# Hybrid attention layer with SwiGLU FFN: the branch joins move to the down matmuls two passes ahead, and the FFN weight loads are ordered ten attention steps later

**Trace summary.** The page is one execution under the profiler, slowest core; times in us unless marked ns, Lnnn a source line. Parts: engine busy times, 40 slices in busy tenths (PEclk is TensorE's granted clock), DMA queues, the critical chain, the costliest instruction groups (busy, mean ns, idle before and its releaser), DMA issues.

```text
span 4101.3 us, 94501 instructions; the slowest of 8 cores (4046.0 to 4101.3 us)
## 1 busy us (share of the span) xinstructions
PE 3629.1 (88%) x29344; PEld 2461.7 (60%) x29344; DVE 2063.4 (50%) x6509; ACT 2027.6 (49%) x4486; POOL 898.2 (22%) x1519
## 2 busy tenths in 40 slices
PE   3788888889888977869999999999999999999999
PEld 1455555555555554546666666666666666666666
DVE  2577888888777866733333333233333333333332
ACT  2477777777777766633324333333333324333332
POOL 3333322321111100021213122121211213122120
PEclk9899999999999986679999999999999999999999
DMA  7889977887777666341212112121221212112120
GB/s 225 158 204 229 221 203 198 208 210 195 187 194 192 182 208 200 112 146 48 79 43 76 51 59 68 43 84 43 63 64 46 82 43 72 55 58 69 43 63 21
DMA packets 428360, 486.61 MB, mean 119 GB/s; under 512 B 119264, under 2 KB 327904, under 8 KB 425184
## 3 DMA queue, kind: packets, MB, share of 16 engines
q1 hardware_dynamic: 427872, 480.58, 43.0%
HBM read 320.40 MB, written 160.07 MB: 117 GB/s over the span
## 4 chain that ended last, share of the span: by engine, by line
PE 61%; issue 10%; DMA 8%; POOL 6%; DVE 6%; SPq 4%; ACT 4%; DVEq 0%; POOLq 0%; ACTq 0%
PE pg L1126 18%; PE pm L1140 15%; PE sps L645 6%; PE mm L254 6%; PE pm L1108 5%; PE tpf L660 4%; POOL uo L1272 3%; DMA qkt<-ob 3%; PE pv L678 2%; PE mm L259 2%; DVE ssb L711 2%; DMA vsc<-vp 1%; DVE PT L721 1%; ACT sg L1220 1%; POOL cst L1241 1%
## 5 line engine op out<-in xcount | busy, mean ns | idle before, releaser
L739 ACT ACTIVATE P<-ssb,usb 128x256 bf16<-128x256 f32 (+1 forms) x2048 | 866.8, 490 | 336.6 <-DVE usb L711 332.8
L1126 PE MATMUL pg<-h2T,Wg 128*128 128x256 bf16 x5632 | 763.4, 281 | 26.7 <-DVE actT L1362 25.4
L1126 PE MATMUL pg<-h2T,Wu 128*128 128x256 bf16 x5632 | 749.2, 277 | 0.0
L1220 ACT ACTIVATE sg<-pg 128x256 f32<-128x256 f32 x704 | 258.1, 380 | 988.6 <-PE pg L1126 935.5
L1362 DVE TENSOR_TENSOR actT<-pg,sg 128x256 bf16<-128x256 f32 x704 | 291.4, 418 | 856.6 <-ACT sg L1220 848.1
L711 DVE CUSTOM_DVE_ANT_0 ssb<-sps,mka 128x256 f32<-128x256 f32 (+1 forms) x1536 | 545.3, 406 | 301.4 <-PE sps L645 246.8
L1126 PEld LDWEIGHTS pg<-h2T,Wg 128*128 128x128 bf16 x5632 | 557.6, 100 | 130.3 <-issue 41.8
L1140 PE MATMUL pm<-Wd,actT 128*128 128x512 bf16 x2816 | 618.1, 379 | 0.0
L1126 PEld LDWEIGHTS pg<-h2T,Wu 128*128 128x128 bf16 x5632 | 560.9, 100 | 76.3
L1306 DVE TENSOR_TENSOR x<-pm,x 128x512 f32<-128x512 f32 x256 | 177.0, 691 | 604.5 <-PE pm L1140 504.3
L1140 PEld LDWEIGHTS pm<-Wd,actT 128*128 128x128 bf16 x2816 | 273.8, 98 | 318.5
(11 more groups left out here) (87 smaller groups left out, 3789.2 us busy)
## 6 DMA issues: line engine op xcount, KB each, us to landing
ublk<-usb SPq DMA_DIRECT2D x128, 264.0 KB, 4.7
udil<-usb SPq DMA_DIRECT2D x128, 264.0 KB, 6.4
uo<-ublk SPq DMA_DIRECT2D x64, 528.0 KB, 4.5
uo<-udil SPq DMA_DIRECT2D x64, 528.0 KB, 5.9
xt<-x SPq DMA_DIRECT2D x64, 512.0 KB, 7.3
x<-x SPq DMA_DIRECT2D x64, 512.0 KB, 3.9
y<-x SPq DMA_DIRECT2D x64, 512.0 KB, 2.9
qkt<-ob SPq DMA_DIRECT2D x208, 128.0 KB, 5.9
```

The source lines that it names most:

```text
L739: ins = act.activation(out=at["P"][J % 3][:, t, lo:256], in_=at["ssb"][(2 * J + pair) % 3][:, t % 2, lo:256], func=AF.Exp, scale=-1.0, bia ...
L1126: ins = pe.matmul(pg[n % NPG][:, w, :], lhsT=W[:, k, f * 128:(f + 1) * 128], rhs=h2T[R % 2][:, k, :], start=(k == 0), stop=(k == 7))
L1220: act.activation(out=sg[n % 2][:], in_=pg[n % NPG][:, 0, :], func=AF.Silu).then_inc(s_sg, 1)
```

**Timings so far.**

| what | value |
|---|---|
| time, median of 3 | 4104.35 us (4101.35 to 4371.83) |
| profiled execution, its own time | 4102.4 us |
| span of the profiled core (6); all cores | 4101.3 us; 4046.0 to 4101.3 us |
| PE / PEld / DVE / ACT / POOL busy | 88% / 60% / 50% / 49% / 22% |
| PE busy and granted clock, 2000 to 2500 us (FFN) | 471.92 of 500 us, 0.97 |
| the same, 2500 to 3000, 3000 to 3500, 3500 to 4000 us | 471.94, 471.85, 471.84 us; 0.97 each |
| PE busy and granted clock, 1450 to 1500 us (mixer) | 42.28 of 50 us, 0.97 |
| the same, 1500 to 1550 us | 25.13 of 50 us, 0.55 |
| DMA share and rate, 1530 to 1540 us | 1.01, 414 GB/s |
| square of 512 columns, ACT, with its accumulator read | 630 + 186 ns |
| square of 1024 columns, ACT, with its accumulator read | 1048 + 193 ns |
| silu (sg), ACT; its product (actT), DVE | 380; 418 ns |
| weighting of one branch (uo L1272), POOL | 1243 ns |

**Reference program.**

```python
for l in range(DEPTH):                               # DEPTH = 1
    h = rmsnorm(x, g_attn[l])
    proj = einsum('bsd,de->bse', h, w_in[l]) + b_in[l]
    qa, ka, va, qb, kb, vb = split(proj)
    oa = sliding_window_sink_gqa(qa, ka, va, sinks[l])   # window 128, 8 heads, 2 kv heads
    ob = dilated_mixture(qb, kb, vb, rel_table)      # three branches (128,1), (512,4), (2048,16),
                                                     # merged by their softmax denominators
    mixed = concat([rmsnorm(oa, g_out_a[l]), rmsnorm(ob, g_out_b[l])])
    x = x + einsum('bse,ed->bsd', mixed, w_o[l])
    h = rmsnorm(x, g_ffn[l])
    act = silu(einsum('bsd,df->bsf', h, w_gate[l])) * einsum('bsd,df->bsf', h, w_up[l])   # D_FF = 2816
    x = x + einsum('bsf,fd->bsd', act, w_down[l])
return rmsnorm(x, g_final)
```

**Patch.** The table AHEAD is kept, as FIRST, for pass 0 alone. From pass 1 on, the joins of the tiles of pass R+1 up to ju have been done in pass R-1: JOIN puts jm, je, jp, jr and ju of tiles 2R+4 and 2R+5 into slots 22 to 25. The pieces that remain for pass R+1 start with js in slot 1 (before: slot 6), the transposes mT stand in slots 7 and 9 (before: 11 and 13), proj in 10 and 12 (before: 13 and 17), and h2T in 16 and 19 (before: 19 and 22). DVE and POOL now take pieces in slots 22 to 25 too. In the mixer, SyncE goes through the orders of ten more attention steps (30 events) before it waits for the last projections and casts and orders the loads of Wo, Wg and Wu.

```diff
--- before.py
+++ after.py
@@ -899,6 +899,8 @@
         weights = ffn_weights()
         d_w = sems("c_early_weights_loaded", 2)
         d_wo = sem("c_wo_loaded")
+        n_early = n_proj + 3 * 10
+        sp_program(events[n_proj:n_early])
         for s_, v_ in [(s_mm, NG * NT), (s_ve, 8 * NT), (s_ce, 8 * NT), (s_ro, 6 * NT), (s_wc, NJW), (s_hT, NTT),
                        (d_wbo[0], 16 * (NJW // 2)), (d_wbo[1], 16 * (NJW // 2))] + [
                            (d_vp[i], 16 * len(range(i, NTT, NVP))) for i in range(NVP)] + [
@@ -910,7 +912,11 @@
                 rows = slice(k0 * 128, (k0 + 2) * 128)
                 sp.dma_start(out=W[:, k0:k0 + 2, :],
                              in_=src[rows, :].rearrange("(k p) c -> p k c", p=128)).then_inc(d_w[j], 16)
-        run(events[n_proj:])
+        sp_program(events[n_early:])
+        pe_program(events[n_proj:])
+        act_program(events[n_proj:])
+        pool_program(events[n_proj:])
+        dve_program(events[n_proj:])
         at_stack.close()
         ps_stack.close()
         done = [(s_exp, 2 * NJ), (s_pv, NJ), (s_evb, NJ), (s_max, 4 * NJ), (s_cp, NJ)]
@@ -997,12 +1003,18 @@
 
 
 
-            AHEAD = {0: [("jm", 0)], 1: [("je", 0), ("jm", 1)], 2: [("jp", 0), ("je", 1)], 3: [("jr", 0), ("jp", 1)],
+            FIRST = {0: [("jm", 0)], 1: [("je", 0), ("jm", 1)], 2: [("jp", 0), ("je", 1)], 3: [("jr", 0), ("jp", 1)],
                      4: [("ju", 0), ("jr", 1)], 6: [("js", 0), ("ju", 1)], 7: [("sq", 0)],
                      8: [("root", 0), ("js", 1)], 9: [("mx", 0), ("sq", 1)], 10: [("root", 1)],
                      11: [("mT", 0), ("mx", 1)], 13: [("proj", 0), ("mT", 1)], 15: [("sq2", 0)],
                      16: [("root2", 0)], 17: [("h2", 0), ("proj", 1)], 19: [("h2T", 0), ("sq2", 1)],
                      20: [("root2", 1)], 21: [("h2", 1)], 22: [("h2T", 1)]}
+            AHEAD = {1: [("js", 0)], 2: [("sq", 0), ("js", 1)], 3: [("root", 0), ("sq", 1)], 4: [("mx", 0), ("root", 1)],
+                     5: [("mx", 1)], 7: [("mT", 0)], 9: [("mT", 1)], 10: [("proj", 0)], 12: [("sq2", 0), ("proj", 1)],
+                     13: [("root2", 0)], 14: [("h2", 0), ("sq2", 1)], 15: [("root2", 1)], 16: [("h2T", 0), ("h2", 1)],
+                     19: [("h2T", 1)]}
+            JOIN = {22: [("jm", 0), ("jm", 1), ("je", 0), ("je", 1)], 23: [("jp", 0), ("jp", 1), ("jr", 0), ("jr", 1)],
+                    24: [("ju", 0)], 25: [("ju", 1)]}
             BEHIND = {0: [("zsq", 0)], 1: [("zroot", 0), ("zsq", 1)], 2: [("y", 0), ("zroot", 1)], 3: [("y", 1)]}
 
             def steps(f, R):
@@ -1011,7 +1023,9 @@
                 if R >= 1:
                     out += [(s, 2 * R - 2 + tt) for s, tt in BEHIND.get(f, [])]
                 if R + 1 < NR:
-                    out += [(s, 2 * R + 2 + tt) for s, tt in AHEAD.get(f, [])]
+                    out += [(s, 2 * R + 2 + tt) for s, tt in (AHEAD if R else FIRST).get(f, [])]
+                if R + 2 < NR:
+                    out += [(s, 2 * R + 4 + tt) for s, tt in JOIN.get(f, [])]
                 return out
 
             def first_steps():
@@ -1294,7 +1308,7 @@
                 for s, t in first_steps():
                     pool_stage(s, t)
                 for R in range(NR):
-                    for f in range(22):
+                    for f in range(26):
                         for s, t in steps(f, R):
                             pool_stage(s, t)
                 for s, t in last_steps():
@@ -1366,6 +1380,8 @@
                 for t in (2 * R, 2 * R + 1):
                     for half in range(2):
                         dve_add_x1(t, g_down(t, half), half)
+                        for s, t2 in steps(22 + 2 * (t % 2) + half, R):
+                            dve_stage(s, t2)
 
             def dve_program():
                 dve.wait_ge(d_const, 48)
```

**Effect.** New time over old: 0.962, so faster.

The changed kernel took 3923.3 us in the profiled execution and 3965.4 us in another (4095 to 4104 us for the kernel before beside it). The ratio to the kernel before, from these two, is 0.962, 95% interval 0.9495 to 0.9744. Some executions of both kernels are longer because one die runs at a lower clock; they are left out, but the one of 3965.4 us still has a little of it (granted clocks of 0.941 to 0.950 on one die and 0.956 to 0.962 on the other, whose slowest core took 3918.1 us).

A forecast was written before the change was run, and what follows sets the result against it. TensorE sets the FFN stage's pace and stops once a pass for mx. From 4104 us, 150 us for the stop and its low clock and 5 us for the weight orders give 3949, so 3950 us, range 3918 to 4005.

The forecast's parts named there:

- The wait vanishes: FFN stage, TensorE before the transposes mT: the once-a-pass wait for mx should vanish in the 30 passes using the new table.
- The clock is part of the price: FFN stage after the stop for mx: slow matmuls cost another 1.4 us a pass, on top of 4.3 us standing still.
- 5 us a pass, 150 in all: FFN stage: gain taken as 5 us a pass, 150 us, below the ceiling because some small waits may appear.
- the ceiling of 4.3 + 1.4 = 5.7 us: FFN stage: most a pass can gain, stop plus low clock; 30 x 5.7 = 171 us over the passes.
- mx is ready 13 us into the pass: Gate/up slots: durations from js on sum to first-tile mx at about 13 us; TensorE wants it at 14.0 us.
- The way to no gain: Slots 0 to 3: js and squares collide with the final norm, mx 4 us late; about 4100 us; within 2%: 0.08.
- What made the join long: Gate/up slots: longest part of the chain to mx, down to GpSimd's 1.24 us weightings, moves out under the down groups.
- The weight orders bring 5 us: Mixer: ordering the weight loads ten attention steps later counts as about 5 us.
- the mixer's stall under the burst of weight loads moves rather than ends: Mixer: the burst's 24 us stop of the attention steps keeps its size, with a wide unit's key load right behind it.

**Why the prediction was right.**

The main cause, as measured: TensorE stopped once a pass for the scaled mixer output mx, because the join of the branches that feeds it (for the two tiles of a pass: minima, two exponentials, reciprocals, six weightings) was woven into the slots of the silus. Moving the join alone under the down matmuls, with every other slot and the weight orders as they were, brought the FFN stage, from the first to the last gate/up matmul, from 2284.3 to 2094.8 us; the whole change has 2103.8 us.

- **The wait vanishes.** The prediction said that the stop before the transposes of mx (mT) would go. It went from 3.2 us a pass (79.9 us in 25 waits) to 0.2 us (6.1 us in 27 waits). It comes back when the distance is taken away: the changed kernel with its first transposes two slots earlier has a stage longer by 152.5 us.
- **The clock is part of the price.** The prediction added 1.4 us of slow matmuls to 4.3 us of standing still. That the clock adds to the price is right: with the first transposes two slots earlier a wait of 3.7 us cost 5.1 us a pass, and the kernel took 4072.1 us; the stop alone, 30 x 3.7 = 111 us on 3923.3, would have given 4034. The 4.3 us were read as one stop for mx, though the waits of the kernel before have 83.1 / 26 = 3.2 us for it and 3.4 us at most. The rest is the 0.8 us for a PSUM buffer within the twelve groups before the stop, and 0.3 us by which their end was put too early besides.
- **5 us a pass, 150 in all.** Measured: 180.5 / 30 = 6.0 us. This term was undersized. The 5 us kept something back for small new waits, of which only 0.2 us came. Even the ceiling of 4.3 + 1.4 = 5.7 us, read from one pass, was low, because the slow stretch after the stop varies: two groups took 4.38 us after the stop that was read and 5.96 us after the next. In the trace of the kernel before the low clock costs 1.7 us in 23 of these 30 passes and 3.4 us in the other seven, 2.1 us on average.
- **mx is ready 13 us into the pass.** It came at 14.1 us (2940.54 - 2926.47), just when TensorE wanted it. The prediction's sum of the work from js (scaling and adding up the branches) to mx had left out a load of ScalarE's function table, 1.28 us at the head of every pass, that the first silu waits for (2928.51 to 2929.79 us). The margin that the sum gave, 1 us, was in truth none, and TensorE waits 0.2 us; the forecast time hardly depended on it. With only the joins moved, js in its old slot 6, behind the final norm, and the transposes in slot 11, there was no pause and the stage was 9 us shorter than with the whole change.
- **The way to no gain.** The prediction feared that js and the squares would collide with the final norm of the pass before and make mx 4 us late. They do share the queues (VectorE runs the final norm's 1.27 us piece from 2934.28 us, between the pieces of the two tiles), but mx was 0.2 us late.
- **What made the join long.** The prediction named GpSimd's weightings alone. They are a part of it (VectorE idled 2.0 us for the first tile's), but it missed the four loads of ScalarE's function table in each pass, two for each exponential, since a silu stood between them. Moving one exponential by one slot in the kernel before, with nothing else changed, took the stage to 2155.8 us, 128.5 us less. Transposes three slots later, with the join untouched, took it to 2173.7 us, and then TensorE waited for PSUM buffers (51.0 us in 1800 us, 105 waits) because silus and products stood in the queues behind the join. On the loads, the Trainium skill (ScalarE: Activation LUTs, What ACT_TABLE_LOAD costs) states about 1283 ns for one, plus a drain of about 1380 ns; the trace agrees with the first (1.28 us) and shows no such drain here: the accumulator read ends at 2953.82, the load starts at 2953.84 and the exponential at 2955.13 us, 1.3 us in all.
- **The weight orders bring 5 us.** Alone, in the kernel before, they gave a ratio of 0.999 (0.9942 to 1.0039): no effect that can be measured, and 5 us lie within that interval. That the mixer's stall under the burst of weight loads moves rather than ends was right: the chain of waits has one piece of 23.0 to 25.2 us there (two cores), before 24.2, now at the keys of the next wide attention unit, whose load is ordered right behind the weights. The Trainium skill (DMA: Bandwidth & Descriptors, Queues, rings and completion order) says that each DMA engine consumes the descriptors of a ring in their order; the trace is in line with it: the keys' load was ordered by 1539.9 us, the DMA share is 1.00 to 1.04 from 1530 to 1560 us, and TensorE's wait for the keys ends at 1565.2 us.

In the total the gain of the FFN stage was taken 30 us too small, and the 5 us for the orders do not show: the first gate/up group starts at 1789.5 us before and at 1791.0 us after. The 3950 us forecast were 27 us above the 3923.3 measured, which is near the lower end of the range of 3918 to 4005 us. That 3950 us lies between the two executions behind the ratio (3923.3 and 3965.4 us) is luck, since the stage was forecast 30 us too long.

**What to carry to other kernels.**

Where one engine streams and the others feed it through in-order queues, look at what stands between two pieces of the feeding stream, function-table loads among them: here moving the exponential of one tile next to that of the other was worth 128.5 us, without any new overlap. Count the distance from the start of a side chain to its consumer in time, and leave a margin: a sum that left 1 us, less than a slot of 1.75 us, left none in the trace. A stop of 3.7 us that lowered TensorE's clock cost 1.4 times its length here. The burst of weight loads in the shared order queue was not made cheaper by ordering it ten attention steps later.

**What was not expected of the hardware.**

The clock falls after some stops and not after others. From 2970 to 2974 us TensorE of the kernel before stands for 3.2 us, and the granted clock of that stretch is 0.89. After the stop the windows view (columns as above) has TensorE at half clock, 1.2 GHz, and then back at 2.4 GHz:

```profile
2974.00:2977.00 3.00, 3.00 (x19) 2.33 (x20) 1.24 (x3) 2.79 (x6) 1.48 (x4) 0.50 0.62 160
2977.00:2981.00 4.00, 4.00 (x24) 2.90 (x23) 0.42 (x1) 0.38 (x1) 0.00 (x0) 0.63 1.20 308
2981.00:2985.00 4.00, 4.00 (x27) 2.18 (x26) 1.58 (x3) 0.38 (x1) 0.00 (x0) 1.00 0.46 112
```

After the stop of 1.9 us in the kernel with both exponentials in one slot it does not move:

```profile
2916.00:2918.00 2.00, 0.47 (x5) 0.17 (x2) 1.90 (x4) 0.95 (x2) 0.83 (x2) 1.00 0.00 0
2918.00:2922.00 4.00, 3.65 (x38) 3.35 (x39) 1.73 (x5) 3.36 (x9) 1.48 (x4) 1.00 0.68 182
```

So the gain per microsecond of stop removed is not even: 2.1 us less of stops a pass (3.2 to 1.9, and 0.8 to none) brought 4.1 us, and in the changed kernel the end of the last 1.9 us brings 1.7 more ((2155.8 - 2103.8) / 30).

The length of the stop does not decide it alone. In that same kernel the clock did fall in two of the 31 passes, after stops of 2.3 and 2.2 us (granted clock 0.50 from 3328 to 3331 us). In the changed kernel with the first transposes two slots earlier, one stop of 3.7 us was followed by the full clock (1.00 from 3230 to 3240 us), the 29 others of about that length by the half clock. What decides it is left open.
